# Layer 0's modulation: two kinds in the preamble, four inside latent attention

## The edit

- The preamble multiplies only kinds 0 and 1 (shift and scale ahead of attention), 2048 columns, as sixteen tiles of 128 columns: the weight tile is stationary and the two conditioning vectors move, so the result stands in columns at once.
- The other four kinds are 32 tiles of the same form: two ahead of the norm, five in the stretch between the projection and the heads, one in the first head's preparation and three in each head. They have two buffers, one of them half of the rotary tables, which is loaded again after the last tile.
- The square sums, the root and the scaled x of the first norm are formed during the preamble; the copies of x come after the conditioning vectors. The vectors for the recurrent layer move behind the first norm on VectorE.

```diff
-                with pe.Fori(0, 2) as i:
-                    for q in range(7):
-                        if q < 6:
-                            pe.wait_ge(first_mod_in[q % 3], i * 32 + (16 * (q // 3) + 16))
-                            for kt in range(KT):
-                                last = nc.tensor.matmul(psum[q % 2][0:2, 0, :], silu_c[:, kt * 2:kt * 2 + 2],
-                                                        first_mod_w[q % 3][:, kt * 512:(kt + 1) * 512],
-                                                        start=(kt == 0), stop=(kt == KT - 1))
-                            last.then_inc(first_mod_used, 1)
-                        if q:
-                            pe.wait_ge(first_mod_row, i * 6 + q)
-                            for k in range(4):
-                                last = nc.tensor.matmul(psC[:, 1, bass.ds(i * 48 + ((q - 1) * 4 + k) * 2, 2)],
-                                                        first_mod_rows[:, (q - 1) % 2, k * P:(k + 1) * P],
-                                                        ident[0:2, 0:2], start=True, stop=True)
-                            last.then_inc(first_mod_turned, 1)
+                for u in range(KT):
+                    pe.wait_ge(first_mod_in[u % 3], 16 * (u // 3 + 1))
+                    for t in range(2):
+                        for kt in range(KT):
+                            last = nc.tensor.matmul(psA[:, 0, (2 * u + t) * 2:(2 * u + t + 1) * 2],
+                                                    first_mod_w[u % 3][:, (kt * 2 + t) * P:(kt * 2 + t + 1) * P],
+                                                    silu_c[:, kt * 2:kt * 2 + 2], start=(kt == 0), stop=(kt == KT - 1))
+                    last.then_inc(first_mod_used, 1)
+                    if u == 4:
+                        pe.wait_ge(square_done, KT)
+                        PRE[2].wait(pe, "lamdiff")
+                        sum_rows(psD, ones, [square_sum0], TH).then_inc(sums_done, 1)
...
+            def late_mod(i, n):
+
+                pe.wait_ge(late_mod_in[n % 2], i * 48 + 16 * (n // 2 + 1))
+                for kt in range(KT):
+                    last = nc.tensor.matmul(psD[:, 1, bass.ds(i * 12 + (late_at + 2 * n), 2)],
+                                            late_mod_w[n % 2][:, kt * P:(kt + 1) * P], silu_c[:, kt * 2:kt * 2 + 2],
+                                            start=(kt == 0), stop=(kt == KT - 1))
+                last.then_inc(late_mod_used, 1)
...
             for layer in range(DEPTH):
+                if layer == 0:
+                    pe.wait_ge(gains_ready, 1)
+                    for n in range(2):
+                        late_mod(0, n)
                 norm(2 * layer)
...
                     acts.wait(pe, "m5")
-                    pes.mark(sum_rows(psA, blocks, mla_sq[5:6], TH), "sskr")
+                    pes.mark(sum_rows(psB, blocks, mla_sq[5:6], TH), "sskr")
+                    for n in range(2, 7):
+                        late_mod(0, n)
                     dves.wait(pe, "kr")
...
                         scores(h, 3)
                         if more:
                             ssqr(n)
+                            acts.wait(pe, "evqr", n)
+                        late_mod(h.i, KT + 3 * h.k)
+                        if more:
                             gkn(n, range(0, 1))
...
                         scores(h, 4)
                         if more:
+                            acts.wait(pe, "evkn", n)
+                        late_mod(h.i, KT + 3 * h.k + 1)
+                        if more:
                             sskn(n)
+                        late_mod(h.i, KT + 3 * h.k + 2)
+                        if more:
                             gv(n, range(0, 1))
...
+                    sp.wait_ge(late_mod_used, 4 * KT)
+                    sp.dma_start(tables[:, 2 * NLAT:4 * NLAT], a["tables"][:, 2 * NLAT:4 * NLAT]).then_inc(tables_in, 16)
```

More of the change, by code:

```diff
@@ L226, in build @@
         first_mod_in = [sem(f"first_mod_in{b}") for b in range(3)]
-        first_mod_row = sem("first_mod_row")
         mod_in = [sem(f"mod_in{b}") for b in range(MRING)]
@@ L234, in build @@
         first_mod_used = sem("first_mod_used")
-        first_mod_turned = sem("first_mod_turned")
-        mod_ready = sem("mod_ready")
+        gains_ready = sem("gains_ready")
+        late_mod_in = [sem(f"late_mod_in{b}") for b in range(2)]
+        late_mod_used = sem("late_mod_used")
         mod_turned = sem("mod_turned")
         mod_summed = sem("mod_summed")
-        scratch_free = sem("scratch_free")
         x_done = sem("x_done")
@@ L257, in steps @@
             return tuple(Steps(sem(f"{name}_{e}"), names, base) for e, names in (("pe", pe), ("act", act), ("dve", dve)))
-        PRE = [Steps(pre_pe, ["x0", "x1", "x2", "x3", "x4", "x5", "x6", "x7", "vecs", "bmod", "lam"]),
+        PRE = [Steps(pre_pe, ["vecs", "bmod", "x0", "x1", "x2", "x3", "x4", "x5", "x6", "x7", "lam"]),
                Steps(pre_act, ["vecs", "silu", "lamexp", "sp"]),
-               Steps(pre_dve, ["ready", "lamsum", "lamdiff", "lamall", "bmod", "splog"])]
+               Steps(pre_dve, ["ready", "bmod", "lamsum", "lamdiff", "lamall", "splog"])]
         MIN = steps("mla_in", ["sscq", "ssckv", "sskr", "rotkr", "turned"],
@@ L550, in build @@
         mod_acc = [[c(MUNIT) for _ in range(2)] for _ in range(2)]
-        first_mod_w = [work[:, k * KT * 512:(k + 1) * KT * 512] for k in (2, 1, 0)]
-        first_mod_rows = work[0:2, WORK - 2 * 512:WORK].rearrange("p (b n) -> p b n", b=2)
+        first_at = QT * D + 1024 + T
+        first_mod_w = [work[:, first_at + k * 2 * D:first_at + (k + 1) * 2 * D] for k in range(3)]
+        first_rms = tables[:, 2 * NLAT:2 * NLAT + T]
+        late_mod_w = raw[2], tables[:, 2 * NLAT:4 * NLAT]
+        late_at = 512 - 4 * 2 * KT
+        assert first_at + 6 * D <= WORK
         c = Carve()
@@ L642, in _, with mla_in_panel @@
                     sp.dma_start(vec_rows[0][r:r + 2, half * 64:half * 64 + 64], src).then_inc(const_in, 16)
[L645 to L655, removed]
+            win = a["mla_w_in"][0].rearrange("(k p) n -> p k n", p=P)
+            wm = a["w_mod"][0].rearrange("(k p) n -> p k n", p=P)
+            def mla_in_panel(t):
+                c0 = t * P if t < 5 else 576
+                if t >= 2:
+                    sp.wait_ge(split_done, t - 1)
+                sp.dma_start(raw[t % 2][:, :].rearrange("p (k n) -> p k n", k=KT),
+                             win[:, :, c0:c0 + P]).then_inc(raw_in[t % 2], 16)
+            for u in range(KT):
+                if u >= 3:
+                    sp.wait_ge(first_mod_used, u - 2)
+                sp.dma_start(first_mod_w[u % 3].rearrange("p (k n) -> p k n", k=KT),
+                             wm[:, :, u * 2 * P:(u + 1) * 2 * P]).then_inc(first_mod_in[u % 3], 16)
+                if u in (3, 4):
+                    mla_in_panel(u - 3)
             for layer in range(DEPTH):
                 if layer == 0:
-                    win = a["mla_w_in"][0].rearrange("(k p) n -> p k n", p=P)
                     uq = a["mla_w_uq"][0].rearrange("(k p) n -> p k n", p=P)
@@ L662, in _ @@
                     wo = a["mla_w_o"][0]
[L663 to L671, removed]
+                    ph = phases["mla"]
@@ new lines, in head_panels @@
+                    def head_panels(g):
+                        for j, source in enumerate((uq[:, :, bass.ds(g * 192, 192)], ukv[:, :, bass.ds(g * 256, 256)])):
+                            kts, cols = ph.shape[j]
+                            sp.wait_ge(split_done, g * 2 + (ph.first + j - 1))
+                            sp.dma_start(raw[j][:, 0:kts * cols].rearrange("p (k n) -> p k n", k=kts),
+                                         source).then_inc(raw_in[j], 16)
+                    def late_mod(i, n):
+                        if n >= 2:
+                            sp.wait_ge(late_mod_used, i * 6 + (n - 1))
+                        sp.dma_start(late_mod_w[n % 2].rearrange("p (k n) -> p k n", k=KT),
+                                     wm[:, :, bass.ds(i * (6 * P) + (2 * D + n * P), P)]).then_inc(late_mod_in[n % 2], 16)
@@ new lines, in _ @@
+                    mla_in_panel(2)
+                    mla_in_panel(3)
+                    sp.wait_ge(sums_done, 1)
+                    late_mod(0, 0)
+                    sp.wait_ge(scaled_done, KT)
+                    for n in range(1, 4):
+                        late_mod(0, n)
+                    mla_in_panel(4)
+                    mla_in_panel(5)
+                    head_panels(0)
+                    head_panels(1)
+                    for n in range(4, KT):
+                        late_mod(0, n)
@@ new lines, in _ @@
+                    with sp.Fori(0, HEADS // 2 - 1) as i:
+                        for k in range(2):
+                            for j, source in enumerate((uq[:, :, bass.ds(i * 384 + (k + 2) * 192, 192)],
```

(188 more changed lines are left out.)

## The program it belongs to

```python
def trunk_layer(l, x, cond, ctx):
    mod = (silu(cond) @ w_mod[l] + b_mod[l]).reshape(cond.shape[0], 6, D_MODEL)[:, :, None, :]
    h = rmsnorm(x, g_norm1[l]) * (1.0 + mod[:, 1]) + mod[:, 0]
    out, ctx_tensors = token_mixer(l, h, ctx)          # layer 0: latent attention, 8 heads
    x = x + mod[:, 2] * out
    h = rmsnorm(x, g_norm2[l]) * (1.0 + mod[:, 4]) + mod[:, 3]
    x = x + mod[:, 5] * swiglu(h, w_ffn_in[l], w_ffn_out[l])
    return x, ctx_tensors
```

## Baseline

| what | us |
|---|---|
| time, median of 3 runs | 3601.03 (3597.85 to 3603.68) |
| profiled execution, its own time | 3609.12 |
| its span in the trace | 3606.8 |
| PE busy (share of the span) | 3318.1 (92%) |
| PEld busy | 3011.4 (83%) |
| DVE busy | 1878.0 (52%) |
| ACT busy | 1132.7 (31%) |

### Profiler output for the unedited kernel

How to read it: one execution, slowest core, us unless ns; L and a number is a source line. 1 busy time by engine, 2 the same in 40 slices (tenths; PEclk the granted TensorE clock), 3 DMA queues, 4 the chain that set the end, 5 groups by cost and what they waited for, 6 DMA issues and landing times.

```text
span 3606.8 us, 52935 instructions
## 1 busy us (share of the span) xinstructions
PE 3318.1 (92%) x20320; PEld 3011.4 (83%) x20320; DVE 1878.0 (52%) x2728; ACT 1132.7 (31%) x1742; POOL 117.5 (3%) x72
## 2 busy tenths in 40 slices
PE   7979898999998998899999788989999897899999
PEld 2556677999987776789999766779999897899999
DVE  2133346858354666466763544567573688533333
ACT  1334433211125555232111333232111377321111
POOL 0311100000000000000000221000000000000000
PEclk9989999999999999899999899999999999999999
DMA  7300013444221110153532210143432221222222
GB/s 260 109 21 13 18 33 120 145 146 142 74 82 37 42 47 17 47 176 120 177 93 70 57 31 18 35 145 124 162 123 76 62 67 47 59 76 76 76 74 77
DMA packets 421861, 304.11 MB, mean 84 GB/s; under 512 B 12019, under 2 KB 389494, under 8 KB 421622
## 3 DMA queue, kind: packets, MB, share of 16 engines
q1 hardware_dynamic: 411412, 293.23, 26.2%
q10 hardware_dynamic: 10338, 9.41, 0.8%
HBM read 298.49 MB, written 4.10 MB: 84 GB/s over the span
## 4 chain that ended last, share of the span: by engine, by line
PE 83%; DVE 7%; ACT 5%; DVEq 2%; issue 2%; ACTq 1%; DMA 1%; SPq 0%
PE psB L310 29%; PE psA L310 29%; PE psD L310 7%; PE psC L373 3%; PE psA L354 2%; PE psC L326 2%; PE psC L365 2%; PE psB L354 2%; ACT h_hi L1392 1%; PE psA L761 1%; ACT work L1389 1%; PE psB L761 1%; ACTq L1391 1%; ACT work L412 1%; DMA raw<-in_w_ffn_in 1%
## 5 line engine op out<-in xcount | busy, mean ns | idle before, releaser
L1410 ACT ACTIVATE w_hi<-raw 128x1024 fp32r<-128x1024 f32 (+1 forms) x309 | 319.3, 1035 | 1165.2 <-PE psB L310 766.2
L1943 DVE TENSOR_TENSOR w_lo<-raw,w_hi 128x1024 fp32r<-128x1024 f32 (+1 forms) x309 | 367.9, 1192 | 347.8 <-ACT w_hi L1410 347.5
L310 PE MATMUL psA<-h_hi,w_hi 128*128 128x320 f32 x1616 | 384.5, 320 | 72.0 <-DVE h_lo L2014 59.9
L310 PE MATMUL psB<-h_hi,w_hi 128*128 128x320 f32 x1616 | 370.0, 310 | 15.5 <-DVE w_lo L2296 15.5
L310 PE MATMUL psA<-h_lo,w_hi 128*128 128x320 f32 x1616 | 375.4, 314 | 0.0
L310 PE MATMUL psA<-h_hi,w_lo 128*128 128x320 f32 x1616 | 375.1, 314 | 0.0
L310 PE MATMUL psB<-h_lo,w_hi 128*128 128x320 f32 x1616 | 369.2, 310 | 0.0
L310 PE MATMUL psB<-h_hi,w_lo 128*128 128x320 f32 x1616 | 369.1, 310 | 0.0
L310 PEld LDWEIGHTS psA<-h_hi,w_hi 128*128 128x128 f32 x1616 | 273.9, 192 | 91.9 <-issue 43.8
L1973 DVE SCALAR_TENSOR_TENSOR work<-work,silu_c 128x1024 f32<-128x1024 f32 x252 | 312.5, 1281 | 12.4 <-issue 0.9
L310 PEld LDWEIGHTS psB<-h_hi,w_hi 128*128 128x128 f32 x1616 | 271.0, 188 | 17.1 <-DVE w_lo L2296 17.1
(11 more groups left out here) (290 smaller groups left out, 5137.8 us busy)
## 6 DMA issues: line engine op xcount, KB each, us to landing
raw<-in_w_ffn_in SPq DMA_DIRECT2D x176, 512.0 KB, 3.9
work<-in_w_mod SPq DMA_DIRECT2D x144, 512.0 KB, 4.8
raw<-in_w_ffn_out SPq DMA_DIRECT2D x64, 512.0 KB, 3.9
work<-in_w_mod SPq DMA_DIRECT2D x12, 2048.0 KB, 7.9
raw<-in_w_ffn_out SPq DMA_DIRECT2D x32, 384.0 KB, 3.3
raw<-in_diff_w_in SPq DMA_DIRECT2D x24, 512.0 KB, 3.8
raw<-in_lru_w_in SPq DMA_DIRECT2D x16, 512.0 KB, 4.0
raw<-in_gqa_w_in SPq DMA_DIRECT2D x12, 512.0 KB, 3.8
```

The source lines that it names most:

```text
L310: last = nc.tensor.matmul(out[:, b, 0:half], w[slot][:, kt * cols + c0:kt * cols + c0 + P], r[:, o:o + half], start=(kt == 0 and p == 0), ...
L1410: nc.scalar.activation(w_hi[s][:, 0:n], raw[s][:, 0:n], ACT.Copy).then_inc(hi_done, 1)
L1943: nc.vector.tensor_tensor(w_lo[s_][:, 0:n], raw[s_][:, 0:n], w_hi[s_][:, 0:n].bitcast(F32), ALU.subtract).then_inc(split_done, 1)
```

## Measured

Run time stayed within half a per cent, down by 0.25%.

The kernel with the change takes 3595.57 us (median of 15 runs, 3583.88 to 3607.64), the kernel before on the same chips 3603.68 us; the ratio is 0.9975 with a 95% interval of 0.9965 to 0.9985. That is 8 us less, where about 50 were forecast.

The account below looks back on a forecast made before the run. The prediction took TensorE and a chain with almost nothing beside it as the bound where the change acts; 76 - 21 - 3 - 2 = 50 us less gave 3551 us, stated as 3553, range 3535 to 3588.

Parts of the forecast that it names:

- 51.1 gained of 76: Start up to the first projection: with the shortened preamble the projection reaches full pace at about 72 us, 76 us earlier.
- what the late tiles give back: From the norm to the output projection: 21 us over eight heads, 3 us at the rotation, 2 us for the table reload.
- The preamble's 128 multiplies: Preamble's sixteen tiles: priced from the turn's small multiplies at 0.245 us each, 31.4 us in all, ending at about 56.
- the half clock as its main doubt: Preamble's tiles: two columns per weight load may not hold the clock; at half, 63 us for them, kernel about 3585 us.
- The run-up of 15 us: From the first h_hi to the projection at full pace: the 15 us of the kernel before stay.
- two late tiles hide ahead of the norm: Ahead of the norm: two of the 32 late tiles, 1.96 us each, are hidden.
- A head pays 2.6 us for its three tiles: Each head: three tiles of 5.9 us partly fill 4.4 us of idle TensorE, leaving about 2.6 us to pay.
- The wait ahead of the rotation: Between projection and heads: five late tiles go into a 9.9 us wait; 3 us allowed for refilling two buffers.
- Over the eight heads the tiles cost 21 us: All eight heads: about 2.6 us a head for the late tiles, 21 us in all.
- the reload of the rotary tables: Ahead of the output projection's panels: loading the tables again costs 2 us.

## Review

### Why the prediction was wrong

The main cause of the small gain is the clock. Tiles in which the weights stand still and only two columns move did not keep TensorE's clock up in the preamble: from 30 us on the granted clock stood at 0.50 while TensorE was busy without a gap, an instruction took 211 ns in place of 111, and the preamble ended at 80 us. With 128 columns moving over the same weights, and nothing else changed, the clock stood at 1.00, the preamble ended at 55.9 us and the kernel took 3563.38 us, 40 us less than before in place of 8.

The profiled executions differ by 7 us where 50 were forecast. Of the 43 us between, some 25 lie ahead of the projection (51.1 gained of 76), some 12 in what the late tiles give back (37.7 in place of 26), and 6 in the code behind them, which is the same.

Point by point:

- *The preamble's 128 multiplies take 31.4 us, at 0.245 us each, and end at about 56 us.* This step failed. The price holds at a granted clock near 1.00: the first 36 instructions took 111 ns each, 0.22 us a multiply, at 0.97, and the preamble with 128 columns moving took 30.8 us in all, at 1.00. The price came from the small multiplies of the kernel before that turn rows into columns. They stood, four or eight at a time, between chunks with 512 columns moving, in a preamble with a granted clock of 0.97, and so showed the price only beside that other work: the turn at 46.82 us took its 0.98 us at 1.00. A turn's weight load of 2 rows by 128 columns took 187 ns, one of 128 rows by 128 columns 191 ns in the preamble with 128 columns moving (medians), so the smaller load does not explain the miss. The prediction named the half clock as its main doubt and priced it, at 63 us for the tiles and 3585 us for the kernel, but kept it out of its sum. The trace of the kernel before shows the clock that the doubt is about: 0.50 from 26.00 us to the first chunk at 30.48, 0.74 in that chunk of 9.47 us, and 1.00 in the third, of 6.96. The half that it set in for the new tiles is what the kernel after showed, 0.50 from 30 us on. The tiles took 51.4 us of the 54.2 from first to last, since their first 4 us still ran at 0.97. The measured 3595.57 us is above 3585 too, as that figure still priced the late tiles at 26 us.
- *The run-up of 15 us from the first activation tile (`h_hi`) to the projection stays, and two late tiles hide ahead of the norm.* It took 14.9 us, so they did.
- *A head pays 2.6 us for its three tiles: 5.9 us of multiplies, of which idle time takes up part.* The six full heads paid 2.75 us on the mean. The idle time was rightly sized: it shrank from 4.4 us a head to 1.2, by 3.2 where 3.3 were counted on. The clock was left out. Four heads at a granted clock of 0.92 paid 3.6 us (40.9 us each, against 37.3 at 0.95 before); the one that ran at 1.00 in both kernels paid 1.9 (37.52 against 35.62); the other paid 0.4, at 1.00 in place of 0.95. That the mean comes out near the forecast is partly luck. With 64 columns moving in the late tiles all six heads ran at 1.00 and took 37.65 us on the mean.
- *The wait ahead of the rotation (a small multiply between the projection and the heads) takes five tiles and gives back 3 us.* The stretch from the second projection tile to the rotation grew by 6.6 us, from 51.53 to 58.12. The chain shows loads of 3.68 and 3.80 us that wait for a buffer, and behind each a tile of 3.6 us at a granted clock of 0.50. Had these two tiles taken the 1.69 us of the first of the five, the growth would be 2.8 us (an estimate), close to the forecast. With one multiply of eight made in each late tile, and all loads and waits kept, the stretch took 51.51 us, and the growth was gone. With 64 columns moving it still took 57.86 us, and the two tiles behind the loads ran at 0.58 and 0.50; what would hold the clock there is not shown.
- *Over the eight heads the tiles cost 21 us, the last like the others, and the reload of the rotary tables 2.* The last head was mis-sized. It has no preparation of a next head for its three tiles to stand in: from the seventh head's output to the output projection it took 31.35 us in place of 21.34, 10 us more. The tiles took 8.0 us there (1.68, 2.76 and 3.58, at granted clocks of 1.00, 0.57 and 0.50), TensorE's idle time shrank by only 0.6, where a full head's shrank by 3.2, and the granted clock of the whole stretch was 0.73 in place of 0.92. With the late multiplies cut to an eighth 4.4 us of that stayed, 2.7 of them a wait for a late tile's load; with 64 columns in the late tiles 8.0 us stayed. The one tile in the first head's preparation stood in no term; it took 2.5 us. No cost of the reload shows: it was issued at 486 us, the output projection followed the last head's output at 499 us without a wait, and from there to the feed-forward stage 0.4 us were lost.

The sum that these terms make: 51.1 gained, 10.7, 16.5, 10.0 and 0.4 given back, 13.5 us ahead at the feed-forward stage. The remaining 3000 us are the same code, and lost 6.2 us more in the two profiled executions. In the three variants of the kernel, none of which touches that part, it took 3000.1 to 3007.4 us against 3001.7 before, one execution each; where the 6 us come from was not tried and stays open.

### What to carry to other kernels

Turning a thin multiply round, so that the weights stand still and a few columns move, doubled the price here: 211 ns an instruction at a granted clock of 0.50 in the preamble, in a stretch where TensorE ran nothing else, against 111 at 0.97. Put that case into the sum unless a trace shows the clock held beside such multiplies. A busy TensorE in the profile is no proof of the clock (26.57 us busy of 26.57, at 0.50), so read the granted clock of the very stretch. Repeating the columns cost little here and held the clock in the preamble (1.00) and in the six full heads (1.00), though not between the projection and the heads (0.58 and 0.50): a late tile in a head took 1.73 us with 64 columns and 1.68 with two, both at 1.00, and with 128 columns in the preamble and 64 in the late tiles a gain of 8 us became one of 47. And when work is spread over the turns of a pipeline, price the last turn by itself: here its idle time took up 0.6 us of three tiles, that of a full head 3.2.

### What the runs showed of the hardware

The granted clock fell while TensorE was fully busy: 36 instructions in 4 us at 0.97, then 126 in 26.57 us at 0.50, with weights of 128 columns loaded for every two columns moved. The same multiplies with 128 columns moved ran at 1.00, at 273 ns by the records of one instruction in place of 352 (medians), so that more work per instruction took less time. The low clock reached past the tiles: in a head of the kernel with the wide preamble and two-column late tiles the same 198 to 199 instructions took 40.70 us at a granted clock of 0.92 or 37.72 us at 1.00, one head after the other. In the first of the two the third tile took 3.21 us and the six instructions of a projection behind it 2.13 us, both at 0.50; in the second these took 1.68 and 1.15 us, both at 1.00. And more columns did not hold the clock everywhere: between the projection and the heads, where TensorE had been idle for 2.0 us ahead of a tile, that tile and the second one behind it ran at 0.58 and 0.50 with 64 columns moving.
